# Hybrid decoder trunk on eight cores: row maxima in the softmax, and transposes by DMA in layer 1

### What is the reference?

```python
# S = 4096, D_MODEL = 1024, D_FF = 2816, 8 query heads of 64 over 2 key heads, BLK = WINDOW = 128
for l in range(2):
    x = x + 0.5 * rms_norm(swiglu(rms_norm(x, ffn1_pre_g[l]), ...), ffn1_post_g[l])
    proj = rms_norm(x, mix_pre_g[l]) @ w_in[l]
    y_a = gelu(gate) * rg_lru(conv4(lru_x), ...)
    y_b = sliding_window_attention_sinks(q, k, v, attn_sinks[l])
    y_c = conformer_conv(glu_in, ...)
    y = concat([rms_norm(y_a), rms_norm(y_b), rms_norm(y_c)])
    x = x + rms_norm(y @ w_out[l], mix_post_g[l])
    x = x + 0.5 * rms_norm(swiglu(rms_norm(x, ffn2_pre_g[l]), ...), ffn2_post_g[l])

def sliding_window_attention_sinks(q, k, v, sinks):   # a block of 128 queries sees 2 x 128 keys
    scores = where(mask, q @ k.T / 8, -1e30)
    m = maximum(max(scores, axis=-1), sink)
    p = exp(scores - m)
    p = p / (sum(p, axis=-1) + exp(sink - m))
    return p @ v
```

### What does the change do?

Softmax: `QMAJ` turns true in both layers. The scores come out with the queries on the partitions, two heads to a PSUM bank; the mask is added by a matmul with the identity (`MASKPE`); VectorE takes each row's maximum (`rmax`) and combines it with the sink; ScalarE takes the exponential of each head by itself; and the probabilities are transposed before the product with v. `PDMAT` picks by layer how: in layer 0 by TensorE with a copy out of PSUM, in layer 1 by a DMA transpose (`dmat`). `DMAT`, by layer too, does the same to the normed rows in `prenorm` and to the attention's output: in layer 1 they go by DMA transpose, in layer 0 as before. `RATE` goes from 0.25 to 0.18, and the planner's figures for issuing a DMA and for a DMA transpose are changed. `prenorm` gets the layer as an argument in its four calls.

```diff
@@ -448,8 +448,10 @@
 LAT_SAME = 0.06
 LAT_DMA = 2.0
 DMA_RATE = 0.28
-DMA_ISSUE = 0.12
-DMAT_COST = 1.6
+DMA_ISSUE = 0.32
+DMAT_COST = 2.6
+DMAT_ISSUE = 1.4
+DMAT_Q = "sp"
 
 
 class Plan:
...
@@ -645,10 +648,16 @@
                         h.idx = h.pool.free.pop(0)
                         h.pool.turn += 1
                     op.start = now
-                    if op.nbytes:
+                    if op.nbytes and e == "act":
+                        t = op.nbytes / DMA_RATE * 1e-6
+                        flow2 = max(flow2, now) + (2.0 * t if flow > now else t)
+                        flow = max(flow, now) + t
+                        op.fin = flow2
+                        free_at[e] = now + op.dur
+                    elif op.nbytes:
                         flow = max(flow, now) + op.nbytes / DMA_RATE * 1e-6
                         op.fin = flow
-                        free_at[e] = now + DMA_ISSUE
+                        free_at[e] = now + op.dur
                         inflight.append(op.fin + LAT_DMA)
                     else:
                         op.fin = now + op.dur
...
@@ -768,13 +777,12 @@
             self.chained = op
         return op
 
-    def ttr(self, out, a, b, scale, init, accum):
-        return self.put("dve", [("ttr", (out, a, b, scale, init, accum), {})], [a, b, init], [out, accum],
-                        (width(out) + 230) / 960.0)
+    def rmax(self, out, in_):
+        return self.put("dve", [("rmax", (out, in_), {})], [in_], [out], (width(in_) + 130) / 960.0)
 
     def dmat(self, out, in_, also=()):
         n = 256 * width(in_)
-        return self.put("sp", [("dmat", (out, in_), {})], [in_], [out], DMA_ISSUE, nbytes=int(n * DMAT_COST), also=also)
+        return self.put(DMAT_Q, [("dmat", (out, in_), {})], [in_], [out], DMAT_ISSUE, nbytes=int(n * DMAT_COST), also=also)
 
     def trs(self, group, ident):
         rd, wr, calls = [ident], [], []
...
@@ -794,12 +802,11 @@
 
 
 def _dmat(P, out, in_):
-    return P.add("sp", lambda e: e.dma_start_transpose(out, in_), [in_], [out], dma=True)
-
-
-def _ttr(P, out, a, b, scale, init, accum):
-    return P.add("dve", lambda e: e.tensor_tensor_reduce(out, a, b, scale, init, ALU.add, ALU.min, accum),
-                 [a, b, init], [out, accum])
+    return P.add(DMAT_Q, lambda e: e.dma_start_transpose(out, in_), [in_], [out], dma=True)
+
+
+def _rmax(P, out, in_):
+    return P.add("dve", lambda e: e.tensor_reduce(out, in_, mybir.AxisListType.X, ALU.max), [in_], [out])
 
 
 def _scan(P, out, a, u, h0):
...
@@ -848,11 +855,13 @@
 NMIX = 2
 NMT = 8
 MIXW = 3.5
-DMAT = False
-QMAJ = False
+DMAT = (0,1)
+PDMAT = (0,1)
+QMAJ = True
+MASKPE = True
 EARLY = 0
 PAIR_RATE = 0.6
-RATE = 0.25
+RATE = 0.18
 NST = 3
 
 
...
@@ -1102,7 +1111,7 @@
-        def prenorm(xt, xnt, t):
+        def prenorm(xt, xnt, t, l):
             xb = R.buf(b2pool)
             ss = small()
             R.act(xb, xt, AF.Square, scale=1.0 / 32.0, accum=ss, ahead=(xnt[:, :, t * 128:(t + 1) * 128],))
...
@@ -1111,7 +1120,7 @@
             R.flex(lambda: R.act(xb, xt, AF.Copy, scale=rs), lambda: R.ts("dve", xb, xt, rs, ALU.mult),
                    lambda: R.ts("pool", xb, xt, rs, ALU.mult))
             o = xnt[:, :, t * 128:(t + 1) * 128]
-            if DMAT:
+            if DMAT[l]:
                 R.dmat(o, xb)
                 return
             p = R.buf(pt).bitcast(BF16)
...
@@ -1335,20 +1344,30 @@
                         sa, sb_ = R.buf(pm), R.buf(pm)
                         lo = 0 if prev else 128
                         sv = [(sa, sb_)[i // 2][:, (i % 2) * 256 + lo:(i % 2) * 256 + 256] for i in range(4)]
-                        R.mms([(sv[i], QT[prt, i, blk * 128:(blk + 1) * 128],
-                                KT[prt, blk * 128 + lo:blk * 128 + 256], True, True) for i in range(4)],
-                              (sb_, pb, ptb, yb))
-                        nm = small(4)
-                        mk = MSKF[:, lo:256]
+                        group = []
+                        for h2, s in ((0, sa), (2, sb_)):
+                            if MASKPE:
+                                group.append((s.rearrange("p (h k) -> p h k", h=2)[:, :, lo:256], IDB[:],
+                                              spread(MSKF[:, lo:256], [[0, 2], [1, 256 - lo]]), True, False))
+                            for i in (h2, h2 + 1):
+                                group.append((sv[i], QT[prt, i, blk * 128:(blk + 1) * 128],
+                                              KT[prt, blk * 128 + lo:blk * 128 + 256], not MASKPE,
+                                              not MASKPE or i == h2 + 1))
+                        R.mms(group, (sb_, pb, ptb, yb))
+                        mx, nm = small(4), small(4)
+                        for i, s in ((0, sa), (2, sb_)):
+                            s2 = s.rearrange("p (h k) -> p h k", h=2)[:, :, lo:256]
+                            if not MASKPE:
+                                R.tt("dve", s2, s2, spread(MSKF[:, lo:256], [[0, 2], [1, 256 - lo]]), ALU.add)
+                            R.rmax(mx[:, i:i + 2], s2)
+                        R.stt("dve", nm, mx, -0.125, par(l, "nsnk", g * 4, 4), ALU.mult, ALU.min)
                         for i in range(4):
-                            R.ttr(sv[i], sv[i], mk, -0.125, par(l, "nsnk", g * 4 + i), nm[:, i:i + 1])
-                        for i in range(4):
-                            R.act(pb[:, i * 256 + lo:(i + 1) * 256], sv[i], AF.Exp, scale=-1.0, bias=nm[:, i:i + 1])
+                            R.act(pb[:, i * 256 + lo:(i + 1) * 256], sv[i], AF.Exp, scale=0.125, bias=nm[:, i:i + 1])
                         es4 = small(4)
                         R.tt("dve", es4, par(l, "snk", g * 4, 4), nm, ALU.add)
                         R.act(es4, es4, AF.Exp)
                         hs = [i * 2 + h for i in range(4) for h in range(0 if prev else 1, 2)]
-                        if DMAT and prev:
+                        if PDMAT[l] and prev:
                             R.dmat(ptb.rearrange("p (k c) -> p k c", k=8), pb)
                         else:
                             p = R.buf(pm).bitcast(BF16)
...
```

More of the change, by code:

```diff
@@ L583, in run @@
         flow = 0.0
+        flow2 = 0.0
         inflight = []
@@ L819 @@
 PROG_CALLS = {"act": Prog.act, "tt": Prog.tt, "ts": Prog.ts, "stt": _stt, "copy": Prog.copy, "recip": Prog.recip,
-              "memset": Prog.memset, "mm": Prog.mm, "tr": Prog.tr, "dma": Prog.dma, "scan": _scan, "dmat": _dmat, "ttr": _ttr, "select": _select}
+              "memset": Prog.memset, "mm": Prog.mm, "tr": Prog.tr, "dma": Prog.dma, "scan": _scan, "dmat": _dmat, "rmax": _rmax, "select": _select}
 WNAMES = ["ffn1_pre_g", "ffn1_w_gu", "ffn1_w_down", "ffn1_post_g", "mix_pre_g", "w_in",
@@ L1093, in first_norms @@
                 R.dma(xt, x_rows(l, c, t))
-                prenorm(xt, XNTS[v % 2], t)
+                prenorm(xt, XNTS[v % 2], t, l)
         def power(out, in_, eps):
@@ L1182, in down @@
                             if which == 1:
-                                prenorm(xr[:, t, :], xnt, t)
+                                prenorm(xr[:, t, :], xnt, t, v // nch)
                             else:
@@ L1444, in mixer @@
                 residual(xr, t, parts, EPS)
-                prenorm(xr[:, t, :], xnt, t)
+                prenorm(xr[:, t, :], xnt, t, l)
         MIX = [("win", s) for s in (2, 3, 1, 0)] + [("wout", s) for s in range(2)]
```

### What did one profiled run look like?

How to read it: one execution, slowest core, us unless ns; L and a number is a source line. 1 busy time by engine, 2 the same in 40 slices (tenths; PEclk the granted TensorE clock), 3 DMA queues, 4 the chain that set the end, 5 groups by cost and what they waited for, 6 DMA issues and landing times.

```text
span 5096.2 us, 95373 instructions; the slowest of 8 cores (5018.6 to 5096.2 us)
## 1 busy us (share of the span) xinstructions
PE 4814.2 (94%) x23724; PEld 2200.4 (43%) x23724; DVE 3360.2 (66%) x5363; ACT 2918.2 (57%) x6015; POOL 888.8 (17%) x640
## 2 busy tenths in 40 slices
PE   6887899999999999999999999999999999988899
PEld 2333344444444444444444444444444444443343
DVE  5667767677676767767586566766657676574643
ACT  4456755656657575664556556465655556544543
POOL 0023211212121121211111121111211111141210
PEclk9998999999999999999999999999999999998787
DMA  8983895989779797735344453444545344443232
GB/s 248 278 261 123 273 290 179 284 252 277 238 217 275 224 284 217 250 127 192 128 166 152 157 190 131 157 164 148 182 151 191 128 157 168 158 163 108 100 112 99
DMA packets 285183, 968.14 MB, mean 190 GB/s; under 512 B 26104, under 2 KB 119520, under 8 KB 214880
## 3 DMA queue, kind: packets, MB, share of 16 engines
q1 hardware_dynamic: 284640, 962.03, 58.2%
HBM read 847.64 MB, written 114.29 MB: 189 GB/s over the span
## 4 chain that ended last, share of the span: by engine, by line
PE 79%; DMA 7%; issue 5%; DVE 3%; ACT 3%; POOL 2%; SPq 1%; DVEq 0%; ACTq 0%; POOLq 0%
PE psb L316 77%; DMA stg<-ffn_w_gu 3%; DMA stg<-ffn_w_down 2%; PE psb L320 1%; ACT mt L282 1%; DMA stg<-x 1%; ACT b2k L282 1%; POOL b2k L294 1%; DVE gy L816 1%; POOL mt L285 1%; DMA stg<-w_in 1%; SPq L323 1%; DVE mt L285 0%; ACT small L282 0%; ACT tm L282 0%
## 5 line engine op out<-in xcount | busy, mean ns | idle before, releaser
L316 PE MATMUL psb<-xnT,ring 128*128 128x512 bf16 x11264 | 2535.0, 386 | 52.1 <-DVE ring L294 21.5
L316 PEld LDWEIGHTS psb<-xnT,ring 128*128 128x128 bf16 x11264 | 1112.9, 99 | 1419.0 <-issue 216.7
L282 ACT ACTIVATE tm<-psb 128x512 f32<-128x512 f32 x1120 | 665.2, 594 | 1413.2 <-PE psb L316 1389.9
L316 PE MATMUL psb<-ring,hT 128*128 128x512 bf16 x5456 | 1216.8, 384 | 13.0 <-DVE ring L307 10.9
L282 ACT ACTIVATE tm<-tm 128x512 f32<-128x512 f32 x1472 | 915.5, 629 | 106.5 <-ACT tm L282 3.0
L316 PEld LDWEIGHTS psb<-ring,hT 128*128 128x128 bf16 x5456 | 536.7, 99 | 670.3 <-issue 82.2
L816 DVE SCALAR_TENSOR_TENSOR gy<-cin,par,gy 128x512 f32<-128x512 bf16 x960 | 731.4, 816 | 2.2
L307 DVE COPY tm<-psb 128x512 f32<-128x512 f32 x704 | 482.7, 686 | 348.8 <-ACT tm L282 294.2
L285 DVE TENSOR_TENSOR tm<-tm,psb 128x512 f32<-128x512 f32 x704 | 477.3, 683 | 226.5 <-PE psb L316 215.8
L294 POOL TENSOR_SCALAR tm<-tm,small 128x512 f32<-128x512 f32 x100 | 187.3, 1873 | 1759.4 <-DVE tm L285 1528.9
L316 PE MATMUL psb<-xnT,mring 128*128 128x512 bf16 x1664 | 388.6, 387 | 25.0 <-DVE xnT L307 21.0
(11 more groups left out here) (115 smaller groups left out, 3121.5 us busy)
## 6 DMA issues: line engine op xcount, KB each, us to landing
ring<-scr_gu SPq DMA_DIRECT2D x319, 1024.0 KB
ring<-scr_dn SPq DMA_DIRECT2D x116, 1024.0 KB
stg<-ffn_w_gu SPq DMA_DIRECT2D x352, 256.0 KB
mring<-scr_win SPq DMA_DIRECT2D x48, 1024.0 KB
stg<-ffn_w_down SPq DMA_DIRECT2D x88, 512.0 KB
ring<-scr_dn SPq DMA_DIRECT2D x58, 768.0 KB
mring<-scr_wout SPq DMA_DIRECT2D x32, 1024.0 KB
scr_gu<-ring SPq DMA_DIRECT2D x22, 1024.0 KB
```

Of the source, the lines that this page charges most:

```text
L282: return self.add("act", lambda e: e.activation(out, in_, func, **kw), reads, writes)
L316: return self.add("pe", lambda e: e.matmul(out, lhsT, rhs, start=start, stop=stop), [lhsT, rhs], [out])
```

### What were the times without the change?

| | |
|---|---|
| time, median of 3 runs | 5299.13 us |
| lowest and highest | 5072.48 and 5383.12 us |
| profiled execution, its time | 5097.72 us |
| profiled execution, span of the slowest core | 5096.2 us |
| spans of the eight cores | 5018.6 to 5096.2 us |
| TensorE busy (PE) | 4814.2 us, 94% |
| VectorE busy (DVE) | 3360.2 us, 66% |
| ScalarE busy (ACT) | 2918.2 us, 57% |
| GpSimd busy (POOL) | 888.8 us, 17% |
| chain that ended last | PE 79%, DMA 7%, issue 5%, DVE 3%, ACT 3% |

### What was predicted before the run?

TensorE was taken to bound the kernel; its net loss of about 22 us and 30 us more at the two ends meant no change that matters from the profiled 5097.72 us: 5110 us, range 5030 to 5320.

### What happened to the run time?

The kernel now needs 1.1% more time.

The changed kernel takes 5123.54 us (median of 4 runs, 5121.65 to 5126.51). Against the kernel before its ratio is 1.0114, 95% interval 1.009 to 1.0139: about 58 us slower. Some executions of any kernel run with a lower TensorE clock on a die and last longer, among them the 5299.13 and 5383.12 us of before and, by less, its profiled 5097.72 us; ratios compare the others, for the kernel before 5059.46 and 5072.48 us. The profiled execution took 5121.65 us.

What follows compares the result with a forecast made beforehand.

Steps and rivals of the forecast that it cites:

- the sum: Whole kernel: TensorE loses about 22 us net, the two ends gain 30 us; together no change that matters.
- Only TensorE's work and its stalls count.: Layer 1, 3200 to 3840 us: TensorE bounds, busy 623.75 of 640 us, VectorE 420, ScalarE 361.
- add 175 us of VectorE, hidden in mid-kernel.: Softmax: 256 row maxima at about 0.68 us add 175 us of VectorE, hidden except in the first and last mixers.
- Removed in layer 1, 68 us of TensorE.: Layer 1's 768 b2k and 128 ybn transposes through the identity leave TensorE, 55 + 13 = 68 us.
- Added in layer 0, 36 us for turning the probabilities.: Layer 0: about 500 TensorE transposes of the probabilities at 71 ns each add 36 us.
- 15 us at each end.: First and last mixers: eight score groups each, with maxima and slower turn of the probabilities, add 15 us each.
- The way to a slower end that was named: Layer 1: transposes hold up the weights' queue; 10 us for a third is 640 us, a tenth gives 5160; slower 0.18.
- That layer 1's DMA would take the transposes: Layer 1: the DMA, half idle at a share of 0.46, was assumed to take the 192 transposes.

### Why was the prediction wrong?

The forecast was no change that matters, 12 us over the profiled execution of before. The kernel became 1.14% slower, 58 us. **The main cause is the new softmax.** With the planner's new figures and no DMA transpose, the new softmax takes 5140.14 us where the old one takes 5021.06, 119 us more. Three parts of it were priced, each taken from the changed kernel or from the step before: the turn of the probabilities in layer 0, 48 us; the row maxima, 65 us; the exponentials taken head by head and not in pairs, 52 us. They overlap, so they aren't to be added up, and each edit makes the planner order the engines anew, which is in these prices. The DMA transposes aren't the cause: without them, and with the new softmax, two executions took 5140.14 and 5172.78 us, against 5121.65 to 5126.51 with them; and with the old softmax they shorten layer 1 by about 45 us.

That 5110 lies near 5123.54 is luck. The 5097.72 that it starts from is some 32 us above what that kernel took in its two shortest executions (5059.46 and 5072.48), and a gain of 31 us that wasn't in the sum hid part of the loss.

Point by point:

- *"Only TensorE's work and its stalls count."* Right. Against the old softmax and transposes under the same planner figures, the changed kernel takes 100.6 us longer in the profiled executions, and 83 us of that is idle time of TensorE.
- *The maxima "add 175 us of VectorE, hidden in mid-kernel."* **This is the step that failed.** The size was nearly right, 163 us in 256 instructions. They weren't hidden: without them the kernel took 5056.95 us in place of 5121.65, and of the difference some 38 us lie between the first two mixers and the last two (27 in layer 0, 11 in layer 1), where the sum had nothing. VectorE's busy share of 0.68 says nothing of order. VectorE and ScalarE empty the FFN's PSUM banks in the same queue in which they now take maxima and exponentials. In layer 1 an FFN matmul waits 7.7 us in a mixer for a copy that stands behind the recurrence's scans and then four maxima in a row; without the maxima the wait is 4.8 us. How the 27 us of layer 0 come about wasn't traced.
- *ScalarE's exponentials weren't in the sum at all.* 252 of 593 ns became 512 of about 475 ns, since each head has its own bias. Pairing them again, on top of leaving out the maxima, took the kernel from 5056.95 to 5005.05 us, nearly all of it in the middle of layer 1: over six mixers 1810 us as changed, 1799 without the maxima, 1765 with the pairs too.
- *Removed in layer 1, 68 us of TensorE.* The work did go: over six of the eight mixers it had been 48 us (38.9 for the normed rows, 9.2 for the attention's output), and TensorE's busy time falls by 32.9 us, from 1770.4 to 1737.5. But 26.2 us came back as idle time, and that stretch shortened by 6.7 us alone. With the old softmax the same DMA transposes shorten it by 40.5 us; with the maxima and the head-wise exponentials gone it is 52 us shorter than with transposes on TensorE (1765 against 1817).
- *Added in layer 0, 36 us for turning the probabilities.* Leaving the turn out saved 47.6 us. The 496 transposes hold TensorE 43 us (101.7 less 58.7 in the profiles with and without them), 87 ns each and not the 71 of the transposes in the kernel before; the rest is waits.
- *15 us at each end.* The first two mixers lost 38.5 us and the last two 18.8. So the start was under-sized by more than half. Without the maxima 17.5 us of the former and 18.2 of the latter are gone. What pairing the exponentials gives at the start, 15.3 us on one core and 6 on average, is within what cores differ by.
- *A gain that was overlooked.* The planner's new DMA figures and the slower casting, alone, make the kernel before faster, ratio 0.9939 (0.9913 to 0.9965). Which of the two does it wasn't tried. Without it the change would have cost about 1.8%, not 1.14%.
- *The way to a slower end that was named, DMA transposes that hold up the queue of the weights, at 10 us for each of 64, didn't happen,* and no row gave those 10 us. In all of the changed kernel TensorE waits 21.7 us for turned probabilities, 8 times, at most 4.2, and none of its waits for a DMA is for the FFN's weights. For the mixer's it waits 9.1 us in all, and 7.0 in the kernel that has the new softmax and no DMA transpose. That layer 1's DMA would take the transposes was right: its share rose from 0.46 to 0.61 in 3200 to 3840 us.

### What carries over to other kernels?

An engine that also empties the banks of the critical engine isn't off the critical path, however low its busy share. Before adding work to it, ask what stands behind that work in its queue: here 3 us of maxima and their followers, put between a PSUM bank's data and its copy, lengthened a stall of TensorE from 4.8 to 7.7 us in mixer after mixer. And when a change also touches a planner's figures, run these alone first; they may carry a gain that hides part of the price of the rest.

### What did the hardware show?

**A stall of TensorE costs more than its length.** The changed kernel around the 7.7 us stall of one mixer in layer 1 (3398.1 to 3405.8), by stretches; then the 32 FFN matmuls behind the stall, and 32 of the same kind that follow no stall, from the kernel with the planner's figures alone:

```profile
core 1: us, PE busy (x) PEld busy (x) DVE busy (x) ACT busy (x) POOL busy (x), PEclk, DMA share, GB/s
...
3398.00:3405.70 7.70, 0.11 (x2) 0.00 (x0) 7.66 (x14) 5.62 (x12) 5.00 (x7) 0.69 0.22 92
3405.70:3409.00 3.30, 3.19 (x8) 1.20 (x9) 1.83 (x4) 3.30 (x10) 1.84 (x2) 0.50 0.29 56
...
3412.00:3415.00 3.00, 3.00 (x16) 1.35 (x15) 1.70 (x3) 1.11 (x3) 0.14 (x1) 1.00 0.00 0
...
3405.80 9.72 PE L316 MATMUL psb<-xnT,ring 128*128 128x512 bf16 x32 [7.70 <-ACT b2k L282]
...
3312.53 7.07 PE L316 MATMUL psb<-xnT,ring 128*128 128x512 bf16 x32
```

Before the stall the granted clock is 1.00. After it the clock is 0.50, 1.2 and not 2.4 GHz, for 3.3 us, 0.63 over the next 3.0, and then 1.00 again. The 32 matmuls take 9.72 us in place of 7.07, so the stall cost 2.6 us more than its length. Behind the six stalls of that stretch of layer 1 (six mixers) 32 matmuls take 8.90 to 9.84 us, 14.5 us too many in all. TensorE counts as busy all that time, and that is about what is missing between the 48 us of transposes that left the stretch and the 32.9 us by which its busy time fell. The Trainium skill, "TensorE: Matmul & The Clock Gate", "What's actually happening", says that the throttled clock is the default and that activity releases it; the trace agrees.

**VectorE can hold up GpSimd for many instructions in a row.** GpSimd's and VectorE's rows of the changed kernel's timeline in the last mixer, then from the mixer before it:

```profile
4818.83 19.62 POOL L285 TENSOR_TENSOR mt<-mt 128x512 f32<-128x512 f32 x1 [18.96 <-ACT mt L282]
4838.66 2.48 POOL L285 TENSOR_TENSOR mt<-mt 128x512 f32<-128x512 f32 x2 [0.20 <-POOL mt L285]
...
4800.15 37.19 DVE L823 SCALAR_TENSOR_TENSOR gy<-cin,par,gy 128x512 f32<-128x512 bf16 x56
...
4556.49 2.70 POOL L294 TENSOR_SCALAR tm<-tm,small 128x512 f32<-128x512 f32 x1 [1.00 <-ACT small L282]
...
4555.78 42.94 DVE L823 SCALAR_TENSOR_TENSOR gy<-cin,par,gy 128x512 f32<-128x512 bf16 x56
```

A multiply that takes 1.24 us by itself lasts 19.62 us and ends 1.1 us after VectorE's 56 convolution taps do (4838.45 and 4837.34), though it began halfway through them. The Trainium skill, "SBUF — State Buffer", "SBUF: two separate sides", tells of a pair of ports that VectorE, with two inputs in SBUF, and GpSimd hold by exclusive lock for a whole instruction. The trace agrees with the blocking, and in this run GpSimd doesn't get in between the taps either. But it isn't always so: in the mixer before, GpSimd gets ten instructions through at the start of 56 such taps, the first of them shown here, and the taps take 42.94 us in place of 37.19. What decides between the two isn't shown.

**A DMA transpose occupied the DMA engines for about 1.7 us.** This is an estimate from two totals. The changed kernel's queue is busy for 63.9% of 5120.1 us, the kernel with the planner's figures alone for 58.7% of 5019.5; the difference of 325 us, over 190 transposes, is 1.7 us each on all 16 engines, for 256 KB in 158 of them and 128 KB in 32.
